# A hybrid attention layer on one core: the rotary part of the MLA scores over 128 contraction rows, with zero-filled key arrays

**Trace summary.** How to read it: one execution, slowest core, us unless ns; L and a number is a source line. 1 busy time by engine, 2 the same in 40 slices (tenths; PEclk the granted TensorE clock), 3 DMA queues, 4 the chain that set the end, 5 groups by cost and what they waited for, 6 DMA issues and landing times.

```text
span 2396.2 us, 28325 instructions
## 1 busy us (share of the span) xinstructions
PE 2383.5 (99%) x10825; PEld 1973.5 (82%) x10825; DVE 1839.6 (77%) x2233; ACT 1424.1 (59%) x1713; POOL 0.4 (0%) x5
## 2 busy tenths in 40 slices
PE   9999999999999999999999999999999999999999
PEld 7888888878888887888888888888888888788887
DVE  6898899798976665657656778558998987897855
ACT  6666666654555665666655555456666666655553
POOL 0000000000000000000000000000000000000000
PEclk9999999999999999999999999999999999999999
DMA  7676767656566654776744666557676767566664
GB/s 245 201 230 201 226 204 216 211 179 211 191 193 190 183 160 137 220 220 204 222 129 132 202 197 197 192 179 210 193 232 202 221 207 223 170 213 193 210 192 165
DMA packets 256243, 473.34 MB, mean 198 GB/s; under 512 B 77608, under 2 KB 79600, under 8 KB 256112
## 3 DMA queue, kind: packets, MB, share of 16 engines
q1 hardware_dynamic: 255664, 471.26, 64.4%
q10 hardware_dynamic: 448, 0.34, 0.0%
HBM read 453.70 MB, written 2.10 MB: 190 GB/s over the span
## 4 chain that ended last, share of the span: by engine, by line
PE 96%; DVE 3%; ACT 0%; issue 0%; DMA 0%; SPq 0%; ACTq 0%
PE ps L482 38%; PE ps L502 12%; PE ps L504 12%; PE ps L503 12%; PE ps L604 6%; PE ps L606 6%; PE ps L605 6%; PE ps L678 1%; PE ps L694 1%; DVE wl L1415 1%; PE ps L520 1%; PE ps L705 1%; DVE TL_d L1526 0%; PE ps L512 0%; ACT wh L962 0%
## 5 line engine op out<-in xcount | busy, mean ns | idle before, releaser
L1415 DVE TENSOR_TENSOR wl<-raw,wh 128x1024 fp32r<-128x1024 f32 x773 | 934.6, 1222 | 449.9 <-ACT wh L962 445.0
L962 ACT ACTIVATE wh<-raw 128x1024 fp32r<-128x1024 f32 x773 | 809.2, 1055 | 639.3 <-PE ps L482 336.8
L502 PE MATMUL ps<-wh,hT 128*128 128x512 f32 x1160 | 454.6, 392 | 2.5 <-DVE hT L1435 1.8
L504 PE MATMUL ps<-wh,hT 128*128 128x512 f32 x1160 | 452.2, 390 | 0.0
L503 PE MATMUL ps<-wl,hT 128*128 128x512 f32 x1160 | 452.0, 390 | 0.0
L482 PE MATMUL ps<-wh,hT 128*128 128x512 f32 (+1 forms) x1536 | 413.5, 388 | 1.2 <-DVE om L1684 1.0
L482 PEld LDWEIGHTS ps<-wh,hT 128*128 128x128 f32 x1536 | 284.1, 188 | 57.9 <-issue 1.2
L502 PEld LDWEIGHTS ps<-wh,hT 128*128 128x128 f32 x1160 | 218.2, 188 | 47.6 <-DVE hT L1435 2.1
L504 PEld LDWEIGHTS ps<-wh,hT 128*128 128x128 f32 x1160 | 218.1, 188 | 45.8
L503 PEld LDWEIGHTS ps<-wl,hT 128*128 128x128 f32 x1160 | 218.3, 188 | 44.6
L482 PE MATMUL ps<-wl,hT 128*128 128x512 f32 (+1 forms) x768 | 234.5, 387 | 0.0
(11 more groups left out here) (316 smaller groups left out, 3114.6 us busy)
## 6 DMA issues: line engine op xcount, KB each, us to landing
raw<-in_w_in SPq DMA_DIRECT2D x208, 512.0 KB, 4.1
raw<-in_w_gate SPq DMA_DIRECT2D x176, 512.0 KB, 3.8
raw<-in_w_up SPq DMA_DIRECT2D x176, 512.0 KB, 4.5
raw<-in_w_down SPq DMA_DIRECT2D x176, 512.0 KB, 4.4
raw<-in_w_o SPq DMA_DIRECT2D x32, 512.0 KB, 3.7
raw<-in_w_ple_gate SPq DMA_DIRECT2D x32, 512.0 KB, 4.4
raw<-in_w_br_mla SPq DMA_DIRECT2D x16, 512.0 KB, 4.0
raw<-in_w_br_dil SPq DMA_DIRECT2D x16, 512.0 KB, 3.9
```

The source lines that it names most:

```text
L502: pe.matmul(ps[:, b0 + t, :], xh, wh[:, s, c], start=first, stop=False)
L504: mm = pe.matmul(ps[:, b0 + t, :], xl, wh[:, s, c], start=False, stop=last)
L962: act.activation(wh[:, j % SLOTS, :], raw[:, j % SLOTS, :], ACT.Copy).then_inc(hi_ready, 1)
L1415: dve.tensor_tensor(wl[:, j % SLOTS, :], raw[:, j % SLOTS, :], wh[:, j % SLOTS, :].bitcast(F32), ALU.subtract).then_inc(lo_ready, 1)
```

**Old kernel.**

| | before |
|---|---|
| time, median of 3 runs | 2397.59 us (2396.8 to 2399.08) |
| the profiled execution's own time | 2397.99 us |
| its span | 2396.2 us |
| granted TensorE clock, mean | 0.999 |
| TensorE matmul (PE) busy | 2383.5 us, 99% |
| TensorE weight load (PEld) busy | 1973.5 us, 82% |
| VectorE (DVE) busy | 1839.6 us, 77% |
| ScalarE (ACT) busy | 1424.1 us, 59% |
| chain that ended last | PE 96%, DVE 3% |

**Computes.**

```
q = (cq @ w_uq[i]).reshape(B, S, N_HEADS_MLA, MLA_QK)          # 128 + 64 channels per head
k_rope = jnp.broadcast_to(proj[:, :, None, OFF_KR:OFF_DIL], (B, S, N_HEADS_MLA, MLA_ROPE))
k = jnp.concatenate([k_nope, k_rope], axis=-1)
q = rmsnorm(q, g_q_mla[i]); k = rmsnorm(k, g_k_mla[i])
q = jnp.concatenate([q[..., :MLA_NOPE], rope(q[..., MLA_NOPE:], positions)], axis=-1) * scale_mla
k = jnp.concatenate([k[..., :MLA_NOPE], rope(k[..., MLA_NOPE:], positions)], axis=-1)
o_mla = causal_block_attention(q, k, v).reshape(B, S, N_HEADS_MLA * MLA_V)   # blocks of 128 queries
```

**Change tried.** The rotary query block `rT` now holds only queries, with both heads of a pair in its 128 rows. The keys lie in two arrays: `rK[0]` has the even head's keys in rows 0 to 63 and zeros in rows 64 to 127, `rK[1]` zeros in rows 0 to 63 and the odd head's keys in rows 64 to 127. The rotary matmul of a score runs over all 128 rows of `rT` and `rK[h % 2]`. VectorE fills the zero halves with two memsets in steps k = 6 and 7. TensorE transposes the keys before the queries; at k = 9 ScalarE copies the even key half (64x1024) and then the query block (128x1024), and VectorE the odd key half (64x1024).

```diff
--- before.py
+++ after.py
@@ -165,7 +165,8 @@
         cTh, cTl = at("cTh", 32 * KB, [P, NG, S], F32R), at("cTl", 38 * KB, [P, NG, S], F32R)
         nT = at("nT", 32 * KB, [P, H, 2, S])
         rh = at("rh", 48 * KB, [P, T, 2, H, ROPE])
-        rT = at("rT", 56 * KB, [P, 2, H // 2, S])
+        rT = at("rT", 56 * KB, [P, H // 2, S])
+        rK = [at(f"rK{half}", where * KB, [P, H // 2, S]) for half, where in enumerate((60, 97))]
         sq = at("sq", 56 * KB, [P, H * QK])
         tmpA, tmpB = at("tmpA", 62 * KB, [P, H, ROPE // 2]), at("tmpB", 63 * KB, [P, H, ROPE // 2])
         k_rot = at("k_rot", 96 * KB, [P, T, ROPE])
@@ -765,10 +766,10 @@
                     mm.then_inc(mla_turned, 1)
 
             def mla_scores(h, t):
-                q0, r0 = t * P, (h % 2) * ROPE
+                q0 = t * P
                 keys = (t + 1) * P
                 yield 0, keys, [(nT[:, h, 0, q0:q0 + P], nT[:, h, 1, 0:keys]),
-                                (rT[r0:r0 + ROPE, 0, h // 2, q0:q0 + P], rT[r0:r0 + ROPE, 1, h // 2, 0:keys])]
+                                (rT[:, h // 2, q0:q0 + P], rK[h % 2][:, h // 2, 0:keys])]
 
             pe.wait_ge(ukv_tok, 1)
             pe.wait_ge(ukv_tok_1, 1)
@@ -777,7 +778,7 @@
                     pe.wait_ge(ukv_tok, 2)
                     pe.wait_ge(ukv_tok_1, 2)
                     pe.wait_ge(mla_ready, 2)
-                    for a in range(2):
+                    for a in (1, 0):
                         for h2 in range(H // 2):
                             for t in range(T):
                                 c0 = (h2 % 2) * S + t * P
@@ -1249,7 +1250,10 @@
                     last.then_inc(mla_scaled, 1)
                 if k == 9:
                     act.wait_ge(mla_turned, 1)
-                    act.activation(rT[:, 0, :, :].rearrange("p h s -> p (h s)"), banks(4, UNIT), ACT.Copy)\
+                    act.activation(rK[0][0:ROPE, :, :].rearrange("p h s -> p (h s)"),
+                                   flat[0:ROPE, 6 * BANK:6 * BANK + UNIT], ACT.Copy)
+                    act.wait_ge(mla_turned, 2)
+                    act.activation(rT[:, :, :].rearrange("p h s -> p (h s)"), banks(4, UNIT), ACT.Copy)\
                        .then_inc(rT_q, 1)
                 if k in (11, 13):
                     for h in range((k - 11) * 2, (k - 11) * 2 + 4, 2):
@@ -1810,9 +1814,13 @@
                     dve.tensor_tensor(rh[:, t, 0, :, :], rh[:, t, 0, :, :], iq, ALU.mult)
                     dve.tensor_tensor(rh[:, t, 1, :, :], k_rot[:, t, :].unsqueeze(1).to_broadcast([P, H, ROPE]), ik,
                                       ALU.mult).then_inc(mla_ready, 1)
+                if k in (6, 7):
+                    other = slice((7 - k) * ROPE, (8 - k) * ROPE)
+                    dve.memset(rK[k - 6][other, :, :], 0.0)
                 if k == 9:
-                    dve.wait_ge(mla_turned, 2)
-                    dve.tensor_copy(rT[:, 1, :, :].rearrange("p h s -> p (h s)"), banks(6, UNIT)).then_inc(rT_k, 1)
+                    dve.wait_ge(mla_turned, 1)
+                    dve.tensor_copy(rK[1][ROPE:P, :, :].rearrange("p h s -> p (h s)"),
+                                    flat[ROPE:P, 6 * BANK:6 * BANK + UNIT]).then_inc(rT_k, 1)
                 if k in (11, 13):
                     for h in range((k - 11) * 2 + 1, (k - 11) * 2 + 5, 2):
                         dve.wait_ge(mla_turned, 2 + h + 1)
```

**Outcome.** New time over old: 0.9984, so close to no change.

The kernel became faster by a small amount: 2394.21 us against 2397.65 us, medians of 22 runs each beside each other, a ratio of 0.9984 with a 95% interval of 0.9978 to 0.9990. That is 3.4 us, inside 0.2%.

What follows compares the result with a forecast made beforehand. The prediction took TensorE to bound the kernel, busy throughout the item loop. 16 scores at 0.29 us saved (-4.6 us) plus 0.2 us for added instructions gave -4.4 us, so 2393.1 us, range 2391.3 to 2396.0.

Steps and rivals of the forecast that it cites:

- The saving per score: On TensorE, from a score's start to its transposes: late weight loads go, 1.15 us becomes 0.86, 0.29 us saved.
- The number of scores: In the item loop: the same saving for 128 as for 256 keys, 16 x 0.29 = 4.6 us.
- The sum: Whole kernel: -4.6 us from the scores and +0.2 us for added instructions give -4.4 us.
- The added rows cost nothing: In the rotary matmuls on TensorE: 128 rows take no longer than 64, since columns set a matmul's length.
- The added work: Two VectorE memsets and a ScalarE copy of about 1.0 us, before TensorE's wait for VectorE's copy: 0.2 us allowed.
- The feared way to a slower kernel: Late loads come from changing array, nothing saved; full ScalarE stretch makes TensorE wait 1 to 2 us: 2399.0 us; slower 0.03.

**Why the prediction was right in direction and range, and where its terms were off.**

The measured outcome is 3.4 us less, 2394.21 against 2397.65 us. The main cause is that a score no longer changes between a 128-row and a 64-row weight block. With nothing changed but the rows of the rotary product (64 to 128, in the old arrays, which adds the other head's product into each score) the kernel took 4.5 us less, 2394.01 against 2398.54 us; with all the new arrays and the rows left at 64 it took 2399.65 against 2398.54 us, no gain. Of the about 5 us that the rows give, the changed kernel loses 1 us to the place of a memset: with both memsets moved to a step in which VectorE is idle it took 2393.62 against 2398.54 us, 4.9 us less.

**The saving per score: right mechanism, a little too small.** The prediction read two weight loads that started only with their own matmul, compared the score with dilated scores that stay on 128 rows, and expected 0.29 us. From the start of a score to its transposes 1.15 us became 0.86 us over 256 keys and 0.72 became 0.44 over 128, so just that. But the work behind the score got shorter too: from the first score matmul to the first matmul of the unit, 128 keys took 1.15 us before (911.67 to 912.82) and 0.80 after (902.48 to 903.28). The last 0.06 us lie in the transposes and the value product that follow the second late load; the prediction's sum ended ahead of them. Over the last 14 scores 4.96 us were saved, 0.35 each. Two starts of the kernel before:

```profile
911.67 0.38 PE L678 MATMUL ps<-nT 128*128 128x128 f32 x2
...
912.82 0.70 PE L482 MATMUL ps<-wh,hT 128*128 128x512 f32 x2
```

The Trainium skill, page "TensorEngine Tiling (Array Packing)", section "Key Properties", says: "Changing tiling mode (not just tile) drains the TensorE". The trace agrees as far as it shows this: the late load stands at each change of the row count, 64 to 128 as well as 128 to 64 (over 256 keys 0.33 us of idle weight load each). It does not stand between two 64-row products: with the plain product cut to 64 rows as well, which leaves out half its channels, the second 64-row load started 0.22 us ahead of its matmul. Whether going from rows 0 to 63 to rows 64 to 127 without a change of the count is free, as the words in brackets say, no run here shows.

**The number of scores: the step that was wrong in the sum.** The prediction multiplied by 16. The first two scores brought nothing: what they saved went into a longer wait. Around them TensorE waits for VectorE's eviction of the value sums, and that chain starts when the last value unit ends, before the first score: ScalarE splits the next weights, VectorE follows, then come mask, exponential, normalisation and the eviction. Timeline of the kernel before:

```profile
869.78 1.06 ACT L962 ACTIVATE wh<-raw 128x1024 fp32r<-128x1024 f32 x1 [1.97 <-PE ps L482]
...
870.88 1.22 DVE L1415 TENSOR_TENSOR wl<-raw,wh 128x1024 fp32r<-128x1024 f32 x1 [1.68 <-ACT wh L962]
...
872.02 0.28 DVE L1668 CUSTOM_DVE_ANT_0 prob_m<-ps,m_mla 128x128 f32<-128x128 f32 x1
...
872.53 0.40 ACT L1151 ACTIVATE prob_m<-prob_m,small 128x128 f32<-128x128 f32 x1 [0.39 <-DVE small L1669]
...
873.26 0.29 DVE L1676 TENSOR_SCALAR prob_m<-prob_m,small 128x128 f32<-128x128 f32 x1
...
873.46 1.28 DVE L1657 TENSOR_SCALAR vd<-ps,small 128x1024 f32<-128x1024 f32 x1
```

From the first score to the unit behind the eviction passed 5.26 us before and 5.27 after; the wait in it grew from 0.21 to 0.86 us. All three kernels with 128-row scores (the changed one, the one with early memsets and the one with the old arrays) show 5.26 or 5.27 us and a wait of 0.86. The wait was in the trace before, with 0.21 us: TensorE already waited there for another engine's chain, so time saved on TensorE ahead of it only lengthens the wait. The sum was too large there by 2 x 0.35 = 0.7 us, and the wait grew by 0.65.

**The added rows cost nothing: right.** The records of the rotary matmuls, 16 over 128 and 16 over 256 keys, ran from 275 to 379 ns over 128 rows; over 64 rows without a change ahead of them, in the kernel with both products over 64 rows, from 272 to 376 ns (the middle number is the median of both lengths together):

```profile
L679 PE MATMUL ps<-rK,rT x32: 275/326/379, 871.2 to 930.2; 128*128 128x128 f32 x16, 128*128 128x256 f32 x16
```

```profile
L678 PE MATMUL ps<-rT x32: 272/324/376, 870.7 to 934.2; 64*128 64x128 f32 x16, 64*128 64x256 f32 x16
```

Distances between starts agree. From a product over 256 keys to a late load behind it pass 0.52 us, over 128 rows (907.16 to 907.68, the kernel before) as over 64 (908.51 to 909.03, both products over 64 rows).

**The added work: 0.2 us allowed, 1.1 us lost.** Taken together all scores gave 4.96 us where 4.6 were forecast; this term was 0.9 us off, the most. The prediction followed ScalarE's additional copy to the point where TensorE waits and found room, rightly: it ended at 857.01, 0.85 us before VectorE's copy even began. It took VectorE's copy as unmoved. The 0.15 us of idle that it read there is the weight load's; the matmuls of the kernel before had no idle time at that place, so the copy came just in time. VectorE had run from 853.01 through three splits into this copy without a gap, and TensorE took up the transposes 0.07 us after the copy's end (857.64 and 857.71), so each thing put into this run was paid in full. The first memset fell into a gap that waits for ScalarE anyway. The second (0.91 us, and 0.15 us before it) did not: the copy moved from 856.42 to 857.86 (by 1.1 us, counted from the rotary transposes), the time from the rotary transposes to the first score grew by 1.10 us, and TensorE idled 0.89 us. With both memsets earlier (at k = 3; k counts the units of the first value projection), in a gap of VectorE, that time grew by 0.12 us only and the kernel took 4.9 us less than before.

**The sum.** Forecast were -4.6 + 0.2 = -4.4 us. Measured, from starts of TensorE work in the traces: -16 x 0.35 = -5.6, +0.7 for the two scores ahead of that wait, +1.1 for the memset, together -3.8 us; the time from the rotary transposes to the unit behind the last item became 3.85 us shorter, 91.37 to 87.52. So forecast and this sum are 0.6 us apart, because the errors partly cancelled: the saving per score was too small by 1.0 us over 16 scores, the two scores that brought nothing were counted with 0.7, and the added work was too small by 0.9. That the sum came so near is in part luck. The medians differ by 3.4 us; the 0.4 us between that and the 3.85 lie inside the interval of the ratio, which is 2.4 to 5.3 us.

**The feared way to a slower kernel** (late loads that come from the change of array, and nothing saved) was wrong in its first half: the late loads returned when only the row count was put back in the new arrays. Its second half was near: that kernel took 1.1 us more by the medians, with an interval that includes no difference, and its time from the rotary transposes to the first score grew by 1.1 us. But the wait came from a memset ahead of VectorE's copy and not from a ScalarE stretch too full for one more copy, as the prediction had it.

**What to carry to other kernels.**

If small contractions stand between full ones on TensorE, look at the start of each weight load against its matmul: a load that starts with its matmul at every change of row count is a cost per change (here 0.35 us for a way in and out), and zero rows that keep the count the same take it away for a memset and, here, one more copy. Multiply such a saving only by the places where TensorE isn't waiting for another engine's chain within the same stretch. And put preparation into a step where the engine waits; an added instruction cost its full length here, where the engine ran without a gap into the result that TensorE took up at once.

**What the runs showed of the hardware beyond that.**

A copy out of PSUM of 64 rows by 1024 took as long as one of 128 rows: 1003 ns for both on ScalarE, 1228 against 1218 ns on VectorE. So cutting the copy of the keys into halves of rows did not shorten VectorE's part, and the other half was 1.0 us more for ScalarE. The memset of 64 rows by 1024 is recorded with 912 ns, but with both memsets one behind the other the second started 1.16 us after the first (840.79 and 841.95), so one takes more of VectorE than its record.
